# First inversion level by element, and a new order of gate functions and norms, in a two-layer hybrid trunk

**Profiler page.** How to read it: one execution, slowest core, us unless ns; L and a number is a source line. 1 busy time by engine, 2 the same in 40 slices (tenths; PEclk the granted TensorE clock), 3 DMA queues, 4 the chain that set the end, 5 groups by cost and what they waited for, 6 DMA issues and landing times.

```text
span 1855.0 us, 29482 instructions
## 1 busy us (share of the span) xinstructions
PE 1795.3 (97%) x11406; PEld 1281.0 (69%) x11406; DVE 961.1 (52%) x2254; ACT 517.7 (28%) x1163; POOL 91.1 (5%) x133
## 2 busy tenths in 40 slices
PE   7999999999899999999999999999998999999999
PEld 5777788886655577677467777888756555777763
DVE  2749654534755555533137495555347564655321
ACT  3142412015156622210112424020152665221100
POOL 0000201002200000000000002010022000000000
PEclk9999999999899999999999999999999999999999
DMA  6312412024341045646032233020244211564411
GB/s 213 102 46 69 113 31 46 24 63 132 105 119 35 26 117 155 184 125 185 0 158 74 69 65 100 24 46 25 63 134 142 80 35 35 146 186 125 159 74 40
DMA packets 196529, 170.07 MB, mean 92 GB/s; under 512 B 49248, under 2 KB 186898, under 8 KB 195942
## 3 DMA queue, kind: packets, MB, share of 16 engines
q1 hardware_dynamic: 192164, 150.11, 27.9%
q0 software_dynamic: 4064, 18.03, 3.0%
q10 hardware_dynamic: 162, 0.05, 0.0%
HBM read 153.66 MB, written 21.71 MB: 95 GB/s over the span
## 4 chain that ended last, share of the span: by engine, by line
PE 79%; DVE 11%; ACT 3%; issue 3%; SPq 2%; DMA 1%; ACTq 0%; DVEq 0%
PE PS L947 52%; PE PS L876 6%; DVE arena L1898 3%; PE PS L1329 2%; PE PS L1342 2%; PE PS L1168 2%; PE PS L1150 1%; PE PS L1170 1%; DVE arena L1823 1%; PE PS L1398 1%; SPq L664 1%; PE PS L1053 1%; PE PS L1182 1%; DVE ws L1829 1%; DVE arena L1902 1%
## 5 line engine op out<-in xcount | busy, mean ns | idle before, releaser
L947 PE MATMUL PS<-hT,ring 128*128 128x288 f32 x2384 | 632.5, 410 | 3.8 <-DVE arena L1939 2.3
L947 PEld LDWEIGHTS PS<-hT,ring 128*128 128x128 f32 x2384 | 440.5, 190 | 133.4 <-issue 13.7
L947 PE MATMUL PS<-tt,ws 128*128 128x288 f32 x736 | 208.7, 416 | 11.5 <-DVE sg L1956 4.4
L947 PE MATMUL PS<-zs,owr 128*128 128x288 f32 x768 | 208.9, 414 | 5.3 <-DVE sg L1829 4.1
L947 PEld LDWEIGHTS PS<-zs,owr 128*128 128x128 f32 x768 | 139.9, 191 | 49.3 <-issue 11.5
L947 PEld LDWEIGHTS PS<-tt,ws 128*128 128x128 f32 x736 | 132.9, 190 | 54.6 <-DVE sg L1956 8.0
L876 PE MATMUL PS<-con,arena 128*128 128x128 f32 (+5 forms) x950 | 147.4, 282 | 14.8 <-DMA arena<-in_nsa_k_norm 10.8
L876 PEld LDWEIGHTS PS<-con,arena 128*128 128x128 f32 (+5 forms) x950 | 110.5, 141 | 73.3 <-issue 42.8
L1826 DVE TENSOR_TENSOR sg<-PS,sg 128x288 f32<-128x288 f32 x140 | 63.9, 457 | 139.4 <-PE PS L947 136.9
L947 PE MATMUL PS<-arena 128*128 128x512 f32 (+1 forms) x320 | 124.8, 593 | 2.1 <-DVE sg L1956 2.1
L947 PE MATMUL PS<-tt,ring 128*128 128x288 f32 x368 | 103.2, 412 | 0.0
(11 more groups left out here) (309 smaller groups left out, 2150.6 us busy)
## 6 DMA issues: line engine op xcount, KB each, us to landing
ring<-in_w_in SPq DMA_DIRECT2D x54, 1024.0 KB, 5.5
arena<-in_cache_nsa_kv SPq DMA_DIRECT2D x128, 192.0 KB, 2.7
ring<-in_w_in SPq DMA_DIRECT2D x32, 256.0 KB, 4.4
arena<-in_state_nsa_win SPq DMA_DIRECT2D x32, 256.0 KB, 3.3
arena<-in_cache_nsa_kv SPq DMA_DIRECT2D x128, 64.0 KB, 1.9
arena<-in_w_out SPq DMA_DIRECT2D x4, 2048.0 KB, 8.7
out_win_sample<-in_state_nsa_win POOLq DMA_DIRECT2D x2, 4032.0 KB, 23.2
arena<-in_x_prompt SPq DMA_DIRECT2D x8, 512.0 KB, 5.7
```

The lines of the kernel that those rows point to most:

```text
L947: ins = mm(to, w, x, start=start, stop=stop, skip_group_check=True)
```

**Timings so far.**

| | before |
|---|---|
| median of 3 runs | 1852.76 us (1850.66 to 1856.59) |
| the profiled execution, its span | 1856.95 us, 1855.0 us |
| TensorE busy | 1795.3 us (97% of the span) |
| VectorE, ScalarE, GpSimd busy | 961.1, 517.7, 91.1 us |
| TensorE on the chain that ended last | 79% |

**Reference program.**

```python
kk = jnp.einsum('nbhcd,nbhed->nbhce', kc, kc)
A = jnp.where(strict, bc[..., :, None] * kk * dmat, 0.0) + jnp.eye(C)
u = solve_triangular(A, bc[..., None] * vc)
w = solve_triangular(A, bc[..., None] * kc * jnp.exp(G)[..., None])
...
q = rope(rmsnorm(nsa_q, q_norm), pos) * (NSA_HD ** -0.5)
k = rope(rmsnorm(kv[:, :, 0::2], k_norm[:, None, :]), pos)
...
o_dn = rmsnorm(o_dn, dn_o_norm)
out_dn = (o_dn * jax.nn.silu(dn_z)) @ w_dn_out
```

**Patch.** At the first level the blocks are single rows: X (the inverse) gets its even columns, and Y (its transpose) its odd columns, by elementwise operations of VectorE, from the key products and the tile's B; TensorE's loop begins at level 1. A factor exp(g) of ScalarE goes into X. The fill calls of the dropped level go with it. Around the norms, the gate function of the delta rule's `z` (`zs[:, 8:12]`) is put ahead of the keys' squares, the gate product ahead of the norm "o", the gate function of `zs[:, 4:8]` between the evictions of the transposed keys, and `fill(20)` ahead of the wait on the norms takes the place of `fill(16)` behind it.

```diff
@@ TensorE
                     pe.wait_ge(s["p_b"], past["p_b"] + last_k + 1)
-                    pe.wait_ge(s["p_y"], past["p_y"] + last_k + 1)
+                    n_ix += len(group)
                     levels = 7 if TILES[group[0]][0] < SEQ else 3
-                    for lev in range(levels):
+                    for lev in range(1, levels):
                         sz = 1 << lev
                         for li, k in enumerate(group):
                             n = TILES[k][1]
                             X = xy(li, n, 0)
-                            if lev:
-                                pe.wait_ge(s["i_xm"], past["i_xm"] + n_ix - len(group) + li + 1)
+                            pe.wait_ge(s["i_xm"], past["i_xm"] + n_ix - len(group) + li + 1)
...
                 dense_to(u0 + U_MG0)
+                fill(20, u0 + U_MG2)
                 pe.wait_ge(s["bm_ok"], past["bm_ok"] + 10)
-
-                fill(16, u0 + U_MG2)
@@ ScalarE
                 root_of("dn_k", dsq[:, 4])
+                act.wait_ge(s["gb_ok"], past["gb_ok"] + 1)
+                A(spb[:, 1, :], g4.rearrange("p k h -> p (k h)"), ACT.Exp).then_inc(s["sp_exp"], 1)
...
                     A(dc[:, 4 + n], dc[:, n], ACT.Square).then_inc(s["sq_ok"], 1)
+                take_to(u0 + U_MG0 + 3)
+                act.wait_ge(s["pa"], taken(u0 + U_MG0, "A"))
+                act.wait_ge(s["pv"], taken(u0 + U_MG0, "V"))
+                A(zs[:, 8:12], zs[:, 8:12], ACT.Silu).then_inc(s["silu_ok"], 1)
                 take_before("b_pe", 4 + DN_H)
...
                 root_of("q", rs7[:, 0])
-                take_to(u0 + U_MG0)
-                act.wait_ge(s["pa"], taken(u0 + U_MG0, "A"))
-                act.wait_ge(s["pv"], taken(u0 + U_MG0, "V"))
-                A(zs[:, 8:12], zs[:, 8:12], ACT.Silu).then_inc(s["silu_ok"], 1)
-                A(zs[:, 4:8], zs[:, 4:8], ACT.Silu).then_inc(s["silu_ok"], 1)
...
+                    if k == 1:
+                        A(zs[:, 4:8], zs[:, 4:8], ACT.Silu).then_inc(s["silu_ok"], 1)
@@ VectorE
+                step_back = spb[:, 2, :].rearrange("p (k h) -> p k h", h=DN_H)
+                dve.wait_ge(s["sp_exp"], past["sp_exp"] + 4)
+                link(stt(out=step_back, in0=spb[:, 1, :].rearrange("p (k h) -> p k h", h=DN_H), scalar=-1.0,
+                         in1=gtok[:, :, NG + DN_H:NSM], op0=ALU.mult, op1=ALU.mult))
...
+                        X, Y = (xy(li, n, x) for x in range(2))
+                        dve.wait_ge(s["p_y"], past["p_y"] + k + 1)
+                        for h in range(DN_H):
+                            ins = stt(out=X[:, h, 0:n:2], in0=PS[0:n, 3, h * P:h * P + n:2], scalar=step_back[0:n, k, h:h + 1],
+                                      in1=ident[0:n, 1:n:2], op0=ALU.mult, op1=ALU.mult)
+                        link(ins)
+                        link(add(X[:, :, 0:n:2], X[:, :, 0:n:2], rep(ident[0:n, 0:n:2], DN_H)))
                         dve.wait_ge(s["p_d"], past["p_d"] + k + 1)
...
                         mul(B, bank4(5, n, n), B).then_inc(s["p_b"], 1)
+                        dve.wait_ge(s["p_b"], past["p_b"] + k + 1)
+                        link(stt(out=Y[:, :, 1:n:2], in0=B[:, :, 1:n:2], scalar=-1.0, in1=rep(ident[0:n, 0:n:2], DN_H),
+                                 op0=ALU.mult, op1=ALU.mult))
+                        add(Y[:, :, 1:n:2], Y[:, :, 1:n:2], rep(ident[0:n, 1:n:2], DN_H)).then_inc(s["i_xm"], 1)
...
-                    dve.wait_ge(s["p_b"], past["p_b"] + group[-1] + 1)
-                    for lev in range(levels):
+                    for lev in range(1, levels):
...
+                take_before("ms_ok", 3)
+                dve.wait_ge(s["silu_ok"], past["silu_ok"] + 5)
+                for n in range(2):
+                    if n:
+                        take_before("ms_ok", 4)
+                    gated = zs[:, 8 + 2 * n:10 + 2 * n]
+                    link(mul(gated, gated, dc[:, 2 * n:2 * n + 2]))
                 for h in range(2):
-                    times_roots("o", h, dc[:, 0:4], prm("on")).then_inc(s["bm_ok"], 1)
+                    times_roots("o", h, zs[:, 8:12], prm("on")).then_inc(s["bm_ok"], 1)
...
-                dve.wait_ge(s["silu_ok"], past["silu_ok"] + 5)
-                mul(zs[:, 8:12], zs[:, 8:12], dc[:, 0:4]).then_inc(s["dn_ok"], 1)
+                dve.sem_inc(s["dn_ok"], 1)
```

More of the change, by code:

```diff
@@ L334 @@
     s_pw=4, s_tr=8, s_tb=4, s_ta=4, s_mix=4, s_or=4, s_ot=4, s_z=8, dh_t=1, conv_ok=12, silu_ok=6, dc_ok=1, sp_abs=2,
-    sp_exp=3, gb_ok=1, bm_ok=10, s0_in=128, p_z=5, p_y=5, p_g=20, p_e=5, p_x=5, p_s=5, p_d=5, p_k=15, p_b=5, i_w=31,
-    i_wm=31, i_x=31, i_xm=31, f_mm=5, f_u=4, f_v=6, f_w=6, m_mm=3, u_mm=4, f_m=3, q_w=3, q_s=4, q_n=3, q_oe=4, b_gl=4,
+    sp_exp=4, gb_ok=1, bm_ok=10, s0_in=128, p_z=5, p_y=5, p_g=20, p_e=5, p_x=5, p_s=5, p_d=5, p_k=15, p_b=5, i_w=26,
+    i_wm=26, i_x=26, i_xm=31, f_mm=5, f_u=4, f_v=6, f_w=6, m_mm=3, u_mm=4, f_m=3, q_w=3, q_s=4, q_n=3, q_oe=4, b_gl=4,
     b_pe=8, b_so=1, b_vt=1, b_vn=1, b_vm=4, b_sn=4, dn_ok=1, mg_ok=32, small_in=96, sm_in=32, ln_ok=5, sum_ok=97,
@@ L2111, in _ @@
                 dve.wait_ge(s["bm_ok"], past["bm_ok"] + 4)
-                n_iw = n_ix = 0
+                step_back = spb[:, 2, :].rearrange("p (k h) -> p k h", h=DN_H)
+                dve.wait_ge(s["sp_exp"], past["sp_exp"] + 4)
+                link(stt(out=step_back, in0=spb[:, 1, :].rearrange("p (k h) -> p k h", h=DN_H), scalar=-1.0,
+                         in1=gtok[:, :, NG + DN_H:NSM], op0=ALU.mult, op1=ALU.mult))
+                n_iw = n_ix = n_xm = 0
                 for group in DN_GROUPS:
@@ L2137, in _ @@
                         mul(B, bank4(5, n, n), B).then_inc(s["p_b"], 1)
+                        dve.wait_ge(s["p_b"], past["p_b"] + k + 1)
+                        link(stt(out=Y[:, :, 1:n:2], in0=B[:, :, 1:n:2], scalar=-1.0, in1=rep(ident[0:n, 0:n:2], DN_H),
+                                 op0=ALU.mult, op1=ALU.mult))
+                        add(Y[:, :, 1:n:2], Y[:, :, 1:n:2], rep(ident[0:n, 1:n:2], DN_H)).then_inc(s["i_xm"], 1)
+                        n_xm += 1
                     levels = 7 if TILES[group[0]][0] < SEQ else 3
-                    dve.wait_ge(s["p_b"], past["p_b"] + group[-1] + 1)
-                    for lev in range(levels):
+                    for lev in range(1, levels):
                         sz = 1 << lev
@@ L2247, in _ @@
                     else:
-                        take_to(normed + 2)
+                        take_to(normed + 3)
                     link(mul(x, x, rep(C("cos"), m - n)))
@@ L2252, in _ @@
                     else:
-                        take_to(normed + 3)
+                        take_to(normed + 4)
                     add(x, x, y).then_inc(s["qk_ok"], 1)
```

**Effect.** Run time stayed within half a per cent, up by 0.28%.

The changed kernel takes 1858.15 us (median of 20 runs, 1856.10 to 1860.67) beside 1852.31 us of the kernel before (20 runs, 1850.38 to 1857.09). The ratio is 1.0028, with a 95% interval of 1.0022 to 1.0034: it is slower by 5.8 us.

What follows compares the result with a forecast made beforehand. TensorE was taken to bound the kernel where the change acts. Terms of 14 + 4 us gained less 9 + 2 us lost gave a gain of 7 to 8 us: 1845 us, between 1837 and 1854 us.

Steps and rivals of the forecast that it cites:

- the wait at the norms: Before the keys' sums of squares: TensorE stands still some 4.6 us per layer, 9 us in all, for ScalarE's late squares.
- Products saved by doing the first level of the inversion on VectorE: Delta rule: TensorE drops the first level's products, dense blocks only moved; 14 us less over two layers.
- Under 1 us of new waiting: Delta rule: VectorE's extra operations for X and Y lie ahead of TensorE's arrival after three fills; under 1 us.
- Waits behind the norms: Behind the norms: gate product moved off the path and fill put ahead of the wait; 4 us gained.
- The 3.1 us of waiting on the last norm: Behind the norms: TensorE's wait on the last norm, 3.1 us, was to go.
- the waits at the keys' transposes: At the keys' transposes, behind the norms: about 1 us of waiting was to go.
- The gate function between the evictions of the keys: At the keys' evictions on ScalarE: about 1 us of the gain given back.
- its strongest way to end slower: Norms and delta rule: ScalarE's late squares cost 20 us, VectorE's operations 9 us, about 1862 us; slower had chance 0.13.

**Why the prediction was wrong.**

The prediction was a gain of 7 to 8 us, 1845 us; the kernel took 1858.15 us, 5.8 us more than before. The main cause is two new waits of TensorE, each about 7 us in each of the two layers: for PSUM banks that VectorE empties too late in the delta rule, and for squares and a logarithm that ScalarE does too late at the norms. With either one of them gone the kernel is faster than the one before. With VectorE taking the finished dense units earlier it took 1844.9 us; with the gate function freed from the unit ahead of it, 1845.7 us; with the 12 dense products put back ahead of the norms, which ends the wait at the norms too, 1844.7 us. No run took out both.

The prediction's steps were these. Dense products are those of the stream of projections; a dense unit is 4 of them, 8 records, and goes to one of two PSUM banks in turn. X is the inverse and Y its transpose.

- Products saved by doing the first level of the inversion on VectorE, 14 us forecast: right. TensorE's busy time in the delta rule fell from 214.5 to 200.8 us per layer. Of these 13.7 us, 12 dense products were only moved; 8 records, or 4 products, take 2.11 us, so that is 6.3 us, and 7.4 us per layer or 14.7 us in all were saved.
- "Under 1 us of new waiting" from VectorE's added operations: this step failed. TensorE's idle time in the delta rule went from 1.1 to 8.9 us per layer, 15.6 us in all, more than the products bring. The prediction asked when X and Y would be ready for the first level, and these come nearly in time: with the waits for banks mostly gone, TensorE waited for Y for 0.7 us at most. It did not ask what else VectorE does in that stretch: its takings of dense units stand behind the new operations in its program, and TensorE's dense products, which fill the time until the level starts, wait for a bank. In one such place the taking began 4.4 us after the end of its unit, and TensorE stood for 2.48 us. With two more places for takings, and nothing else changed, the idle time fell to 2.3 us per layer and the kernel's time by 13.2 us. The Trainium skill, on its page "PSUM — Partial Sum Buffer", section "Engine vs sequencer instructions", states that VectorE's and ScalarE's queues are strict first in, first out; the trace agrees, since the taking at 324.16 us ran behind Y though its data had been there for over 4 us.
- The wait at the norms, 4.6 us per layer forecast (ScalarE must take a dense unit and do the gate function ahead of the keys' squares): the mechanism was right, the size was off. It measured 6.83 us. The squares alone were done at 447.33 us, 4.6 us after TensorE was free, as forecast; the missing term is the logarithm of the norm before. The keys' sums are written to the banks that it reads, so that they wait for it too, and it stands behind the squares with a table load of 1.28 us and 0.74 us of its own. The Trainium skill's page "ScalarE: Activation LUTs", section "What ACT_TABLE_LOAD costs", gives 1283 ns for the load, which the trace shows, and about 2.66 us for the whole switch with a drain, which it does not: the unit's taking ended at 442.18 us and the gate function began at 443.49 us, 1.31 us later. The measurement decides.
- Left out altogether: after that wait TensorE ran at half clock for a while. Its busy time in the norms is 69.4 us in the first layer and 69.8 us in the second, and 68.1 us in each with the gate function early, where the same number of dense products lies in that stage: 1.3 and 1.6 us.
- Waits behind the norms, a gain of 4 us less 1 us forecast: it was larger. Idle time of the norms other than the 6.83 us fell from 6.0 to 1.8 us per layer, 8.4 us in all, and that of the attention by 0.8 us per layer. The 3.1 us of waiting on the last norm went as forecast; the waits at the keys' transposes fell from 2.7 to 0.7 us per layer, 4 us in all, where about 1 us was forecast. The gate function between the evictions of the keys gave rise to no wait of TensorE.

Per layer that is 7.4 + 4.2 + 0.8 gained and 7.8 + 6.8 + 1.4 lost, 3.6 us lost, or 7.2 us in two layers; one more spell of half clock, in the second layer's delta rule, cost 1.6 us. The kernel before has such spells as well: two of its runs at a mean granted clock of 1.000 took 1850.0 us, 2.3 us under its median. Together that is 6.5 us lost beside the 5.8 us measured.

The prediction did name both places as its strongest way to end slower, with 20 us for ScalarE's late squares and 9 us for VectorE's operations, which it took to delay each group of tiles by 1.5 us; banks it did not name. It put that at about 1862 us, though its own terms give 11 us more than before, about 1864 us. Measured were 16.6 us (13.7 us of waiting and 2.9 us of half clock) and 15.6 us.

The prediction also took the two parts as terms that add up. They don't. The new order alone brought 7.0 us (1845.7 us) and the inversion alone 8.6 us (1844.1 us), but together they cost 5.8 us: 21 us stand between the sum and the whole. The inversion drops 12 dense products per layer from the delta rule, and so the dense stream is behind when ScalarE, by the new order, must have a certain unit of it before the gate function. With the old inversion that unit came early, and ScalarE's squares started as soon as before; with the products dropped it came late. Of the 21 us, 13.4 us went when the products were put back. A part of the rest may be that both parts draw on the same dense products as filling: with the products put back the attention idled for about 7 us per layer (198 dense records in it), with the inversion alone for 4 us (230 records). That is read from the stages, no run isolates it, and what remains was not taken apart.

**What to carry to other kernels.**

When operations are added to an engine that has slack, look at what stands behind them in its program: if it empties banks there, the engine that fills them is held up, however much slack the busy share shows. When work is taken out of a stream whose filling is counted in steps, each later point that waits for "unit n of the stream" moves, and a change made elsewhere may depend on that point; two changes that each bring time have to be timed together. A profiled run can lie several us (here 4.6) off its kernel's median, so compare stages, layer with layer, rather than spans.

**What the runs showed of the hardware.**

The granted clock of TensorE falls from its upper level (2.4 GHz) to half (1.2 GHz) for some us after idle time, and not each time. In the kernel before, both layers have the same gaps at the keys' transposes. Timeline of TensorE in the first layer and then in the second:

```profile
486.79 1.24 PE L947 MATMUL PS<-zs,owr 128*128 128x288 f32 x4 [2.07 <-DVE sg L1829]
488.66 1.54 PE L876 MATMUL PS<-con,arena 128*128 128x128 f32 x6 [0.63 <-DVE arena L1826]
490.00 4.05 PE L947 MATMUL PS<-zs,owr 128*128 128x288 f32 x8
...
1406.57 1.24 PE L947 MATMUL PS<-zs,owr 128*128 128x288 f32 x4 [2.07 <-DVE sg L1829]
1408.44 0.87 PE L876 MATMUL PS<-con,arena 128*128 128x128 f32 x6 [0.63 <-DVE arena L1826]
1409.15 2.11 PE L947 MATMUL PS<-zs,owr 128*128 128x288 f32 x8
```

The same eight records take 4.05 us and 2.11 us. The windows of the kernel before that hold most of them (busy time of each engine, then the granted clock, the share of the DMA engines and GB/s) show the clock, 0.53 and 1.00:

```profile
490.00:495.00 5.00, 5.00 (x16) 3.75 (x16) 4.21 (x3) 1.14 (x2) 1.13 (x2) 0.53 0.22 79
1410.00:1415.00 5.00, 5.00 (x29) 4.11 (x28) 4.93 (x5) 2.09 (x5) 2.20 (x4) 1.00 0.37 131
```

Leaving out its last 2 us, the profiled run of before has three such spells, all in its first layer, and its norms and attention together take 5.9 us more there than in the second. That is as much as the whole effect measured, and it fits the spread of its runs, 1850.4 to 1857.1 us; of its other runs one at a mean granted clock of 1.000 took 1850.0 us and one at 0.993 took 1859.6 us. The waits for banks show the same: four kernels (the changed one, the inversion alone, the gate function early, the 12 products put back) hold four waits of about 2.5 us each in the delta rule, and in their profiled runs the clock fell at or just behind one, none, three and three of the four. Where it fell once, the delta rule took 1.6 us more (211.3 and 209.7 us). The changed kernel has that one in the delta rule of its second layer, and one spell with each of its two waits of 6.83 us at the norms; for the first of these the windows show 0.58 and 0.74:

```profile
445.00:450.00 5.00, 0.47 (x4) 0.23 (x7) 2.72 (x2) 4.97 (x8) 0.00 (x0) 0.58 0.69 197
450.00:455.00 5.00, 5.00 (x24) 2.98 (x18) 0.46 (x1) 2.41 (x4) 0.00 (x0) 0.74 0.00 0
```
